# Three projection columns beside the first normalisation, its operations moved between engines, and three weight chunks split one stage later

### What does this kernel compute?

```python
h = layer_norm(x, ln_in_g, ln_in_b)              # 2048 x 1024
proj = h @ w_in                                  # 1024 x 5120: 40 columns of 128
h_a, bg_a, cg_a, q, k, v, u_c, v_c, gate_logits = split(proj)   # columns 0-15, then 24 gate columns
y_a = short_conv_mixer(h_a, bg_a, cg_a, conv_w)
y_c = spatial_gating_mixer(gelu(u_c), gelu(v_c), sg_w, ...)
gates = sigmoid(gate_logits + b_gate)
...                                              # attention, merge, w_o, layer norm, routed experts
ffn  = moe(h2, w_gate, w_up, w_down)             # its weights are the "chunks" split ahead here
```

### What does the change do?

- Columns 0, 1 and 2 (was 0 and 1) are computed beside the normalisation, in pieces of 6 of a group's 24 steps (one step is three products), the first piece after the sixth tile is transposed (was: the fifth). Column 2's weights lie in the buffers of the chunk splitting, which starts only after these columns.
- x has four buffers instead of two. POOL takes the root of tile t+1 ahead of the scale of tile t. The normalisation proper moves from DVE to ACT, as an activation with scale and bias; DVE computes only the bias. The weights' low parts are computed at tiles 5, 6 and 7 instead of 0 and 1. ACT evacuates a group's products four to six tiles later.
- The loops over tiles are written out instead of being loops on the chip.
- The first stage splits 25 chunks instead of 28, the second three more, one at the end of each of its first three groups. The last column of the first stage splits one chunk instead of two.
- 8 products whose output nothing reads end the first stage instead of 52.

The core of the diff (of the lines removed only a few are shown, as the code before stands above):

```diff
-FIRST_QK = 2 * (GATES - 2) + 1
+FIRST_QK = 2 * (GATES - 3)
+MORE_CHUNKS = 3
...
-    EARLY = 2
+    EARLY = 3
     GT = NT // P
+    XB = 4
+    PIECE = EARLY * KT // GT
...
-        xt = sb("np_x", [P, 2, D])
+        xt = sb("np_x", [P, XB, D])
...
+                for i in range(2):
+                    load_x(i, i)
                 sp.dma_start(g_row[:], ln_g.partition_broadcast(P)).then_inc(rows_loaded, 16)
                 sp.dma_start(b_row[:], ln_b.partition_broadcast(P)).then_inc(rows_loaded, 16)
+                for i in range(2, XB):
+                    load_x(i, i)
+                sp.dma_start(bias[:], router_bias.partition_broadcast(P)).then_inc(bias_loaded, 16)
                 for b in range(2):
                     load_weights(sp, w_tiles, w_raw, w_loaded, b, b)
                     sp.sem_inc(h_stored[b], 16)
+                sp.dma_start(ps.raw[:], w_tiles[2]).then_inc(third_loaded, 16)
...
+                for q in range(TT):
+                    for i in range(GT):
+                        if q < TT - 1:
+                            sp.wait_ge(scaled, GT * q + i + 1)
+                            load_x(GT * q + i + XB, i)
+                        store_h(q, i)
+                        if q == 2 and i in (1, 2):
+                            sp.wait_ge(w_split, 3 - i if i == 2 else 2)
+                            if i == 2:
+                                sp.sem_inc(w_loaded[0], 16)
+                            load_weights(sp, w_tiles, w_raw, w_loaded, 2 + i, i % 2)
+                        if q > 1 and i < EARLY:
+                            early(q - 2, i)
...
+                def root(t):
                     pool.wait_ge(stat_chain, 4 * t + 4)
-                    nc.gpsimd.tensor_tensor(mv[:, b, 3:4], mv[:, b, 2:3], half[:], ALU.pow).then_inc(rstd_done, 1)
+                    nc.gpsimd.tensor_tensor(mv[:, t % 2, 3:4], mv[:, t % 2, 2:3], half[:], ALU.pow
+                                            ).then_inc(rstd_done, 1)
+                def scale(t):
+                    pool.wait_ge(h_stored[t % 2], 16 * (t // 2) + 16)
                     pool.wait_ge(turned, t + 1)
                     pool.wait_ge(rows_loaded, 32)
                     pool.wait_ge(normed, t + 1)
+                    nc.gpsimd.tensor_tensor(hn[:, t % 2], xt[:, t % XB], g_row[:], ALU.mult).then_inc(scaled, 1)
+                root(0)
+                for t in range(TILES):
+                    if t + 1 < TILES:
+                        root(t + 1)
+                    scale(t)
+                pool.wait_ge(third_loaded, 16)
+                pool.dma_start(ps.dst[0, :, 0], ps.raw[:]).then_inc(ps.stored, 16)
+                pool.wait_ge(ps.stored, 16)
+                pool.wait_ge(product_done, EARLY * TT)
                 load_chunk(pool, ps, 0)
+                for n in range(2):
+                    low_chunk(pool, ps, n, n + 1)
+                with pool.Fori(2, GATES // 2 - 1) as j:
                     for i in range(4):
+                        n = 4 * j - 6 + i
                         low_chunk(pool, ps, n, n + 1)
+                for n in range(FIRST_QK - 4, FIRST_QK - 1):
+                    low_chunk(pool, ps, n, n + 1)
...
+                def normalise(t):
+                    act.wait_ge(shifts_done, t + 1)
+                    nc.scalar.activation(xt[:, t % XB], xt[:, t % XB], ACT.Identity, bias=mv[:, t % 2, 4:5],
+                                         scale=mv[:, t % 2, 3:4]).then_inc(normed, 1)
+                def high_part(t):
                     act.wait_ge(turned, t + 1 + 2)
                     act.sem_inc(passed, 1)
+                    nc.scalar.copy(hT_hi[:, :, bass.ds(t * P, P)], tp[:, t % 2]).then_inc(hi_done, 1)
                 def early(q, m):
                     evacuate(m, EARLY * q + m + 1, q)
                 act.sem_inc(evacuated, EARLY)
+                normalise(0)
                 high_w(0, 1)
+                for t in range(TILES):
+                    if t + 1 < TILES:
+                        normalise(t + 1)
+                    if t == 0:
+                        high_w(1, 1)
+                    if t == 1:
+                        act.wait_ge(third_loaded, 16)
+                        nc.scalar.copy(ps.pair[:, 0], ps.raw[:]).then_inc(w_high, 1)
+                    if t > 0:
+                        high_part(t - 1)
+                    q, i = t // GT, t % GT
+                    if q > 1 and i < EARLY:
+                        early(q - 2, i)
+                high_part(TILES - 1)
+                for m in range(EARLY):
+                    early(TT - 2, m)
                 early(TT - 1, 0)
                 early(TT - 1, 1)
+                high_w(1, 2)
+                early(TT - 1, 2)
...
+                        if t % 2 == 0 and t // 2 < chunks:
+                            high_chunk(act, ps, 2 * m - 6 + t // 2)
...
+                column(GATES - 1, 1, GATES // 2 + 1, 1)
...
+                def statistics(t):
+                    b = t % 2
+                    dve.wait_ge(x_loaded[t % XB], 16 * (t // XB + 1))
                     for c in range(2):
+                        nc.vector.bn_stats(stats[:, b, 6 * c:6 * c + 6], xt[:, t % XB, NT * c:NT * c + NT]
                                            ).then_inc(stat_chain, 1)
                     dve.wait_ge(stat_chain, 4 * t + 2)
                     dve.sem_inc(passed, 1)
+                    if t > 1:
+                        dve.wait_ge(normed, t - 1)
                     nc.vector.bn_aggr(mv[:, b, 0:2], stats[:, b]).then_inc(stat_chain, 1)
                     dve.wait_ge(stat_chain, 4 * t + 3)
                     nc.vector.tensor_scalar(mv[:, b, 2:3], mv[:, b, 1:2], EPS, None, ALU.add).then_inc(stat_chain, 1)
+                def mean_shift(t):
                     dve.wait_ge(rstd_done, t + 1)
-                    nc.vector.tensor_scalar(xt[:, b], xt[:, b], mv[:, b, 0:1], mv[:, b, 3:4],
-                                            ALU.subtract, ALU.mult).then_inc(normed, 1)
+                    nc.vector.tensor_scalar(mv[:, t % 2, 4:5], mv[:, t % 2, 0:1], mv[:, t % 2, 3:4], -1.0,
+                                            ALU.mult, ALU.mult).then_inc(shifts_done, 1)
                 dve.sem_inc(lo_done, 2)
+                statistics(0)
+                mean_shift(0)
+                for t in range(TILES):
+                    if t + 1 < TILES:
+                        statistics(t + 1)
+                    if t > 0:
+                        shift(t - 1)
+                    if t + 1 < TILES:
+                        mean_shift(t + 1)
+                    if t in (5, 6):
+                        low_w(t - 5, t - 5)
+                    if t == 7:
+                        dve.wait_ge(w_high, 3)
+                        nc.vector.tensor_tensor(ps.pair[:, 1], ps.raw[:], f32(ps.pair[:, 0]), ALU.subtract
+                                                ).then_inc(w_split, 1)
+                    if t > 1:
+                        low_part(t - 2)
+                shift(TILES - 1)
+                low_part(TILES - 2)
+                low_part(TILES - 1)
+                low_w(1, EARLY)
+                low_w(0, EARLY + 1)
...
+                def early(q, piece):
+                    for x in range(PIECE * piece, PIECE * (piece + 1)):
+                        m, k = x // KT, x % KT
+                        if k == 0:
+                            if m == 0:
+                                pe.wait_ge(lo_done, GT * q + GT + 2)
+                            if q == 0:
+                                pe.wait_ge(w_split, m + 1)
+                            pe.wait_ge(evacuated, EARLY * q + m + 1)
+                        hi, lo, b = (w_hi, w_lo, m) if m < 2 else (ps.pair[:, 0:1], ps.pair[:, 1:2], 0)
+                        last = product_unit(nc, acc[:, m], hi, lo, hT_hi, hT_lo, b, bass.ds(q * NT, NT), [k])
+                        if k == KT - 1:
+                            last.then_inc(product_done, 1)
+                def column(m, b):
+                    pe.wait_ge(w_split, m + 1)
+                    for t in range(TT):
+                        pe.wait_ge(evacuated, TT * m + t + 1 - TT + EARLY)
+                        product_unit(nc, acc[:, t], w_hi, w_lo, hT_hi, hT_lo, b, slice(t * NT, (t + 1) * NT)
+                                     ).then_inc(product_done, 1)
                 pe.sem_inc(turned, 2)
                 pe.wait_ge(consts, 2)
                 for i in range(GT):
                     turn(0, i)
-                pe.wait_ge(w_split, EARLY)
+                for q in range(1, TT):
                     for i in range(GT):
                         turn(q, i)
-                        early_half(q - 1, i // 2, i % 2)
+                        if i > 0:
+                            early(q - 1, i - 1)
+                        elif q > 1:
+                            early(q - 2, GT - 1)
+                early(TT - 2, GT - 1)
                 for i in range(GT):
+                    early(TT - 1, i)
```

(134 more changed lines are left out.)

6 lines of the change are left out of this document (removed).

### What does the profiler show before the change?

One profiled execution on the slowest core, in us unless ns is written; L12 is line 12 of the kernel. 1 busy time (PEld: TensorE's weight loads), 2 busy tenths in 40 slices (PEclk: granted clock), 3 DMA queues, 4 the chain that ended last, 5 costly groups with the idle time before them and its releaser, 6 DMA issues. The chain is left out here.

```text
span 2072.0 us, 25428 instructions
## 1 busy us (share of the span) xinstructions
PE 1888.6 (91%) x8658; PEld 1508.1 (73%) x8659; DVE 827.7 (40%) x1247; ACT 502.4 (24%) x754; POOL 556.1 (27%) x510
## 2 busy tenths in 40 slices
PE   3799999999999989999999968886999769999996
PEld 2588888877778768877787846665888656776673
DVE  6710101112322236666566646764443333333232
ACT  1222222232332224444444421002111101101110
POOL 5613333323222311110102000001444302443443
PEclk9999999999999999999999989898999779999998
DMA  6646666656565452313222058885333382524410
GB/s 220 204 155 216 219 203 230 221 174 227 194 223 201 160 160 64 103 56 99 69 73 81 29 177 270 241 267 174 123 105 113 115 341 82 203 100 165 172 51 28
DMA packets 131965, 326.87 MB, mean 158 GB/s; under 512 B 12336, under 2 KB 37552, under 8 KB 122032
## 3 DMA queue, kind: packets, MB, share of 16 engines
q1 hardware_dynamic: 113984, 241.95, 34.7%
q0 software_dynamic: 17904, 83.90, 12.0%
HBM read 196.83 MB, written 130.55 MB: 158 GB/s over the span
## 5 line engine op out<-in xcount | busy, mean ns | idle before, releaser
L60 DVE TENSOR_TENSOR w_lo<-w_raw,w_hi 128x1024 fp32r<-128x1024 f32 x40 | 66.4, 1660 | 432.6 <-ACT w_hi L54 393.8
L68 PE MATMUL np_acc<-hT_hi,w_hi 128*128 128x512 f32 (+1 forms) x512 | 202.9, 396 | 4.4 <-DVE hT_lo L335 3.4
L1095 DVE TENSOR_TENSOR_SCAN at_s<-at_s 128x512 f32<-128x512 f32 (+3 forms) x160 | 175.1, 1095 | 70.1 <-POOL at_s L906 40.3
L69 PE MATMUL np_acc<-hT_lo,w_hi 128*128 128x512 f32 (+1 forms) x512 | 201.1, 393 | 0.0
L70 PE MATMUL np_acc<-hT_hi,w_lo 128*128 128x512 f32 (+1 forms) x512 | 201.0, 392 | 0.0
L68 PE MATMUL gm_acc<-hT_hi,w_hi 128*128 128x512 f32 x384 | 154.6, 403 | 3.8 <-ACTq L619 3.8
L68 PE MATMUL at_acc<-hT_hi,w_hi 128*128 128x512 f32 x384 | 152.3, 397 | 5.8 <-PEq L497 5.8
L70 PE MATMUL at_acc<-hT_hi,w_lo 128*128 128x512 f32 x384 | 151.7, 395 | 0.0
L69 PE MATMUL at_acc<-hT_lo,w_hi 128*128 128x512 f32 x384 | 151.4, 394 | 0.0
L69 PE MATMUL gm_acc<-hT_lo,w_hi 128*128 128x512 f32 x384 | 151.2, 394 | 0.0
L70 PE MATMUL gm_acc<-hT_hi,w_lo 128*128 128x512 f32 x384 | 150.7, 392 | 0.0
(11 more groups left out here) (225 smaller groups left out, 3658.1 us busy)
## 6 DMA issues: line engine op xcount, KB each, us to landing
ex_split_scratch<-ps_pair POOLq DMA_DIRECT2D x32, 1024.0 KB, 5.4
gu_w<-ex_split_scratch SPq DMA_DIRECT2D x32, 1024.0 KB, 9.7
mb_gate<-projT_scratch SPq DMA_DIRECT2D x36, 768.0 KB, 8.1
w_raw<-w_in_in SPq DMA_DIRECT2D x40, 512.0 KB, 4.6
ps_raw<-gu_w_in POOLq DMA_DIRECT2D x32, 512.0 KB, 6.0
projT_scratch<-np_out SPq DMA_DIRECT2D x64, 256.0 KB, 2.5
projT_scratch<-gm_out SPq DMA_DIRECT2D x48, 256.0 KB, 2.7
projT_scratch<-at_out SPq DMA_DIRECT2D x48, 256.0 KB, 2.5
```

The source lines that it names most:

```text
L60: nc.vector.tensor_tensor(w_lo[:, b], w_raw[:, b], f32(w_hi[:, b]), ALU.subtract).then_inc(w_split, 1)
L68: nc.tensor.matmul(out, w_hi[:, b, w], hT_hi[:, k, x], start=k == 0, stop=False)
L69: nc.tensor.matmul(out, w_hi[:, b, w], hT_lo[:, k, x], start=False, stop=False)
L1095: nc.vector.tensor_tensor_scan(x, x, x, start, ALU.mult, ALU.min).then_inc(scanned, 1)
```

### How fast was the old version?

| stretch of the profiled execution, us | PE busy, us | DVE busy | ACT busy | POOL busy | granted clock of PE |
|---|---|---|---|---|---|
| 0 to 40 | 7.76 | 25.23 | 7.41 | 20.65 | 1.00 |
| 40 to 60 | 18.41 | 16.42 | 4.72 | 14.41 | 1.00 |
| 60 to 80 | 13.97 | 17.05 | 3.94 | 13.10 | 0.91 |
| 80 to 100 | 14.75 | 15.43 | 4.95 | 12.91 | 0.91 |
| 100 to 120 | 17.63 | 5.80 | 4.85 | 1.70 | 1.00 |
| 140 to 180 | 40.00 (178 products) | 5.16 | 10.79 | 13.08 | 1.00 |
| whole span, 2072.0 | 1888.6 | 827.7 | 502.4 | 556.1 | 0.966 |

### Faster or slower?

The kernel now needs 0.93% less time.

The changed kernel takes 2053.43 us (median of 4 runs, 2049.09 to 2054.84), the kernel before 2072.16 us (4 runs, 2069.2 to 2074.09). The ratio is 0.9907, with a 95% interval from 0.9888 to 0.9926, so it is 15 to 23 us faster. The forecast was 2049 us, in a range of 2041 to 2060 us.

The account below looks back on a forecast made before the run. The prediction put all the gain on PE's path: 16 us net from tile gaps plus 8 us at the first stage's boundary, minus 1 us in the second stage, 23 us in all, giving 2049 us, range 2041 to 2060 us.

Parts of the forecast that it names:

- its largest term: First stage, PE's waits between tiles: the gaps of 46.5 us shrink to about 31 us.
- the clock's: First stage: fewer idle stretches give back 1 to 2 us that PE lost at the lower clock (0.91, 60 to 100 us).
- Gaps between tiles: First stage: shorter PE waits plus clock gain, less 1 to 2 us for bubbles, 16 us net.
- The sixth tile near 38 us: Fill of the first stage: sixth tile turned near 38 us without weights' low parts there, PE idle some 29 us before.
- small bubbles of 1 to 2 us: Tiles 5 to 7, first stage: 1 to 2 us allowed while DVE makes three weight low parts.
- The boundary: End of first stage: 8 idle products for 52 and POOL's last chunk earlier; near 8 us instead of 15.7, 8 us net.
- The 3.8 us: First stage's end: the next stage starts 3.8 us after the idle products; the same was assumed behind the last store.
- the prediction's next limit: First stage's end: last store sets the barrier; evacuation 0.6 us, store 2.5 to 3 us, then 3.8 us.
- The second stage: Second stage: three added chunks fit in ACT's and POOL's slack, four buffers of slack remain; about 0 to 1 us lost.

### Why was the prediction right in its total, and where its steps were off?

**The total.** The forecast was 23 us less, 2049 us; measured were 18.7 us between the medians, 24.7 us between the two profiled executions. The main cause is the one named: PE, which bounds the kernel here, stood idle between tiles and at the boundary of the first stage, and both gaps were cut. The first stage's last product starts 13.7 us earlier (409.2 instead of 422.9 us), the boundary is 10.3 us shorter (5.7 us from that start to the next stage's first product, instead of 16.0). The medians' smaller gain goes with the clock: the profiled execution was the changed kernel's fastest, at 0.969 against 0.965 to 0.967. Why the clock granted differs from run to run, no run here shows. That the sum came so near is partly luck: its largest term was too big by about 5 us, the clock's and the boundary's were too small by 2 to 4 us each.

**Gaps between tiles: 16 us forecast, 13.7 us found, in other shares.** The forecast was that PE's waits shrink from 46.5 to about 31 us, less 1 to 2 us for bubbles, and that the clock gives back 1 to 2 us. The waits shrank to 37.4 us, so they gave 9.1 us and not some 14. The same work of PE took 370.9 us instead of 375.4, so 4.5 us came from faster products; the clock granted between 60 and 100 us went from 0.91 to 1.00. Both halves of the rebuild are needed. With two columns beside the tiles instead of three, everything else as changed, the first stage ended 4.3 us ahead of before instead of 13.7, and the kernel took 2062.23 us: the third column is worth 9.4 us, in gaps that the faster tiles alone leave open. With three columns but slower tiles (6.4 us each) it ended 0.5 us ahead of before, and with tiles at 7.3 us it ended 13.1 us later than before in the profiled execution (the slowest of ten), and the kernel lost its whole gain (median 2075.98 us). PE needs 5.0 us per tile with three columns, and the tiles of the changed kernel come at 4.7 us (4.8 forecast). From 60 to 100 us PE is busy without a gap, at the full clock.

**The sixth tile near 38 us.** This step failed: it is turned at 43.8 us, with PE idle for 34.1 us before it (some 29 forecast), and the first product starts at 45.4 us, later than before (42.6). The prediction took the weights' low parts at tiles 5 to 7 for small bubbles of 1 to 2 us in all. They take 3.2 to 3.3 us each there, against 1.2 us when POOL is not at work, so each adds over 3 us to its tile. Another 3.4 us went in the fill, where ACT waited for the weights' load before it normalised the second tile. That the loss stayed small in the sum comes from PE's full stretch behind it, which was as full as forecast.

**Why the normalisation had to leave DVE.** The prediction counted only its 0.8 us. Put back on DVE, with POOL's root kept a tile ahead, it took 2.85 us: it starts 0.06 us after POOL's scale of the tile before and ends 0.55 us after it. Moved to ACT it takes 1.24 us beside the same scale. So the root taken ahead pays only with the normalisation off DVE; the move to ACT without the root ahead was not run. The Trainium skill, page "SBUF — State Buffer", section "Who interferes with whom", has the rule: DVE and GpSimd share one pair of ports under an exclusive lock, which a `tensor_scalar` in a two-port mode wants, and also a DVE instruction with two SBUF inputs while GpSimd reads, and ACT never waits. The trace agrees, with 2.85 against 0.81 us and 3.2 against 1.2 us; DVE's low part of h, one of whose inputs lies in PSUM, keeps its 1.22 us beside the scale.

**The boundary: 8 us forecast, 10.3 us found, by a cause that the prediction had only half.** It held that the 52 idle products set the boundary, with 3.8 us of their own behind them, and that the last store would set it next: 0.6 us, 2.5 to 3 us and the same 3.8 us again, which is 6.9 to 7.4 us and was put near 8. With 8 products instead of 52 in the kernel before, and nothing else, the second stage still started 16.0 us after the start of the last product, and the kernel took 2075.98 us against 2073.42. What held it was POOL: the next stage starts 8.2 to 8.4 us after POOL issued its last load of a chunk, in the kernel before (8.21 us), in the changed one (8.26 us) and with the last chunk put back late (8.36 us). In the last case, with 8 products, the second stage starts 13.8 us after the start of the last product, and the kernel takes 2062.27 us, 8.8 us more than changed. So the chunk moved up is what shortens the boundary, and the cut of the products had to come with it: with 52 of them in the changed kernel they hold it themselves, for 12.6 us, and the kernel takes 2059.25 us. The 3.8 us was a wait for POOL; behind 52 products that do come last it is 0.5 us. What holds the changed kernel's boundary stays open between two: its 8.26 us fit POOL's load, but the last store lands 0.9 us after that load, and SP, which waits for the store, has 1.1 us left to wait. So the prediction's next limit may be right, though with 1.5 us between the landing and the next stage and not 3.8.

**The second stage: 0 to 1 us lost, 0.3 us found, which proves little.** Its length goes from 297.6 to 297.9 us with three more chunks. But in the other traces it takes 294.4 us without them (the kernel before with 8 idle products) and 297.2 to 299.4 us with them, so a cost of some us is not excluded. After 3.6 us without work its first 6 us are slower: the clock granted is 0.50 and then 0.60 of full speed (1.2 of 2.4 GHz at first), 17 products where 27 would fit, some 2.3 us; the kernel before does 20 in as long. Behind 52 products it is 1.00 at once. Whether that is why taking 44 of them out brings 5.8 us between the medians, though the stage starts 8.2 us earlier, the traces do not show: there the third stage starts 9.1 us earlier.

### What carries over to other kernels?

Before idle work on one engine is taken out of a stage's end, look at which engine is the last to arrive: compare the time from each engine's last issue to the next stage in two traces, and take the one in which it stays the same. When an operation is moved or taken ahead on POOL, look at which DVE operations now start beside it, for they can cost three times their own length (2.85 us instead of 0.81 here). More work put into the gaps of an engine pays only as far as its feeder keeps ahead of the new need: 5.0 us a tile here, which 4.7 us meets and 6.4 us doesn't.

### What did the runs show of the hardware?

- Two kinds of DVE operation, started just behind a 2.4 us operation of POOL, ended 0.55 and 1.07 us after it: the normalisation took 2.85 us instead of 0.81, a subtraction of two tensors in SBUF 3.23 instead of 1.22. A subtraction with one input in PSUM kept its 1.22 us.
- The end of a stage waits for what POOL has issued last, also where that is a load whose data only the next stage needs. Where POOL was clearly last, 8.21, 8.24 and 8.36 us went from the issue to the next stage, of which the load took 5.5 to 5.9 us to land.
- PE's granted clock was 0.50 for some 5 us behind a wait of 3.6 us in the changed kernel, and for 4 us behind waits of 11.6 and 13.8 us in two others; behind a wait of 0.5 us it stayed at 1.00.
